# The first layer's mixer: norm factor applied to results, input in four loads, gate matmuls between projection tiles

### What does this kernel compute?

```
x_n  = x * rsqrt(mean(x*x) + eps) * g
proj = x_n @ w_in                      # gate half and xb half, 1024 each
gate = gelu(proj[..., :1024]);  xb = proj[..., 1024:]
xcat = concat([conv_buf, xb]);  xc = conv_b + sum(xcat[:, k:k+t] * conv_w[k] for k in range(4))
r = sigmoid(xc @ gate_a_w (8 blocks of 128) + gate_a_b);  i = sigmoid(xc @ gate_x_w + gate_x_b)
log_a = -8 * r * softplus(-lam)
h = scan(a = exp(log_a), b = sqrt(-expm1(2*log_a)) * i * xc)
y = (h * gate) @ w_out
x = x + y                              # then the norm and the channel mixer
```

### Which lines change?

- X comes in four loads with a semaphore each; XN is X times the gain, without the norm factor, and is made chunk by chunk as X lands.
- The squares are summed over the chunks on GpSimd, and one matmul behind the first `w_x` tile sums over the partitions. The norm factor RT is multiplied into the results as VectorE evacuates the `w_x` and `w_gate` tiles (before, ScalarE copied them).
- The convolution runs over one wide row (history, prompt and samples with their histories, CW = 312 columns) with four instructions per chunk in place of eight; RG, IG, T1 and T2 have that width too.
- The two gate matmuls of a chunk stand between the projection tiles, two tiles behind, in PSUM banks of their own (4 to 6).
- 1 - a^2 is computed as (exp(2z) + 1) * tanh(-z), in place of a logarithm, an exponential and a product.
- Scan and product with the gate go chunk by chunk, with the evacuations of the last gate tiles between them. The order of the small loads changes: `lru`, `hist`, `h0`, `wg` come before `ident`, `sel`, `iota`.

```diff
 sync:
-            sp.dma_start(X[:], a["x"]).then_inc(x_in, 16)
+            for k in range(X_LOADS):
+                part = slice(k * DC // X_LOADS, (k + 1) * DC // X_LOADS)
+                sp.dma_start(X[:, part, :], a["x"][:, part, :]).then_inc(x_in[k], 16)
 tensor:
-            pe.wait_ge(const_in, 16 * 4)
-            norm(0)
-            project("w_x", XN, come=(xn_ready, XN_MIX0))
-            pe.wait_ge(lru_in, 16 * 4)
-            for k in range(16):
...
-            project("w_gate", XN)
+            def gate_pair(c):
+
+                pe.wait_ge(xc_ready, c + 1)
+                for k in (2 * c, 2 * c + 1):
+                    if k >= 3:
+                        pe.wait_ge(gate_act, k - 2)
+                    pe.matmul(ps[4 + k % 3][:, 0:CW], wg[:, c + DC * (k % 2), :], XC[:, c, 0:CW],
+                              start=True, stop=True).then_inc(gate_done, 1)
+
+            for t in range(2 * DC):
+                mixer_tile(("w_x", "w_gate")[t // DC], t % DC)
+                if t == 0:
+                    pe.wait_ge(ones_ready, 1)
+                    pe.wait_ge(sum_ready, 1)
+                    pe.matmul(ps[7][:, 0:TOK], ones[:], SQ[:, 0, :], start=True, stop=True).then_inc(ss_done, 1)
+                if t == GATE_LAG:
+                    pe.wait_ge(lru_in, 16)
+                if GATE_LAG <= t <= DC:
+                    gate_pair(t - GATE_LAG)
+                if t == DC:
+                    gate_pair(DC - 1)
+            pe.wait_ge(const_in, 16 * 3)
             add_and_norm("w_out", Y, (y_ready, 0), 1)
 scalar:
+            square(0, X, lambda c: act.wait_ge(x_in[c * X_LOADS // DC], 16), decay)
+            for k in range(2 * DC):
+                c = k // 2
+                dst, bias = ((RG, C_GA), (IG, C_GX))[k % 2]
+                act.wait_ge(gate_done, k + 1)
+                act.activation(dst[:, c, 0:CW], ps[4 + k % 3][:, 0:CW], ACT.Sigmoid,
+                               bias=lru[:, bias + c:bias + c + 1]).then_inc(gate_act, 1)
+            act.wait_ge(z_ready, DC)
+            act.activation(T1[:, :, 0:CW], RG[:, :, 0:CW], ACT.Tanh, scale=-1.0)
+            act.activation(T2[:, :, 0:CW], RG[:, :, 0:CW], ACT.Exp, scale=2.0).then_inc(at_ready, 1)
...
             for c in range(DC):
+                act.wait_ge(proj_evac, EVAC["w_gate"] + c + 1)
                 act.activation(GATE[:, c, :], GATE[:, c, :], ACT.Gelu_apprx_tanh).then_inc(gate_ready, 1)
 vector:
-            inv_rms(0, D)
-            scaled(XN, X, G_MIX0, DC, xn_ready)
+            for c in range(DC):
+                dve.wait_ge(x_in[c * X_LOADS // DC], 16)
+                dve.tensor_scalar(XN[:, c, :], X[:, c, :], gains[:, G_MIX0 + c:G_MIX0 + c + 1], None, ALU.mult)\
+                    .then_inc(xn_ready, 1)
...
+            inv_rms(0, D)
...
+            def evacuate_x(c):
+
+                dve.wait_ge(proj_done, PLAIN["w_x"] + c + 1)
+                dve.tensor_tensor(XB[:, c, HIST:HIST + SEQ], ps[c % SLOTS][:, 0:SEQ], RT[:, 0:SEQ], ALU.mult)
...
+            for c in range(1, DC):
+                evacuate_x(c)
+                conv(c)
+                if c > GATE_LAG:
+                    gate_inputs(c - GATE_LAG - 1)
+            for c in range(DC - GATE_LAG - 1, DC):
+                if c == DC - 1:
+                    evacuate_gate(0)
+                ins = gate_inputs(c)
+            link(ins)
+            evacuate_gate(1)
...
+            evacuate_gate(4)
             for c in range(DC):
-                ins = dve.tensor_tensor_scan(LH[:, c, :], LA[:, c, :], LB[:, c, :], 0.0, ALU.mult, ALU.add)
-            link(ins)
-            for c in range(DC):
+                link(dve.tensor_tensor_scan(LH[:, c, :], LA[:, c, :], LB[:, c, :], 0.0, ALU.mult, ALU.add))
+                if c in (2, 4, 6):
+                    evacuate_gate(4 + c // 2)
                 dve.wait_ge(gate_ready, c + 1)
                 dve.tensor_tensor(Y[:, c, 0:SEQ], LH[:, c, 0:SEQ], GATE[:, c, 0:SEQ], ALU.mult)
 pool:
+            pool.wait_ge(sq_ready, 1)
+            for c in range(1, DC):
+                pool.wait_ge(sq_ready, c + 1)
+                ins = pool.tensor_tensor(SQ[:, 0, :], SQ[:, 0, :], SQ[:, c, :], ALU.add)
...
+            ins.then_inc(sum_ready, 1)
```

More of the change, by code:

```diff
@@ L84 @@
 XBW = HIST + SEQ + DB * (HIST + DS)
+CW = XBW - HIST
+X_LOADS = 4
+GATE_LAG = 2
 SCW = SEQ + DB * (1 + DS)
@@ L150, in build @@
         RVF = at("RVF", NX + 2720, [P, TOK])
-        XN = at("XN", 25600, [P, DC, TOK])
         XB = at("XB", 0, [P, DC, XBW])
[L153 to L169, removed]
+        XC = at("XC", 2520, [P, DC, XBW])
+        RG = at("RG", 5040, [P, DC, XBW])
+        IG = at("IG", 7560, [P, DC, XBW])
+        T1 = at("T1", 10080, [P, DC, XBW])
+        T2 = at("T2", 12600, [P, DC, XBW])
+        LA = at("LA", 15120, [P, DC, SCW])
+        LB = at("LB", 17488, [P, DC, SCW])
+        LH = at("LH", 19856, [P, DC, SCW])
+        GATE = at("GATE", 22224, [P, DC, TOK])
+        Y = at("Y", 24528, [P, DC, TOK])
+        wg = at("wg", 26832, [P, 2 * DC, P])
+        XN = at("XN", 28880, [P, DC, TOK])
+        hist = at("hist", 31184, [P, DC, DB, HIST])
+        h0 = at("h0", 31376, [P, DC, DB])
+        lru = at("lru", 31440, [P, NLRU])
+        SP = at("SP", 31504, [P, 10, DC])
+        HS = at("HS", 31584, [P, DC, 1 + DB])
+        CV = at("CV", 31656, [P, DC, (1 + DB) * HIST])
         HB = at("HB", 0, [P, P, SEQ])
@@ L273, in build @@
         raw_full = [sem(f"raw_full{s}") for s in range(SLOTS)]
-        x_in, const_in, lru_in, sk_in, mla_in, out_dma = map(sem, (
-            "x_in", "const_in", "lru_in", "sk_in", "mla_in", "out_dma"))
+        x_in = [sem(f"x_in{k}") for k in range(X_LOADS)]
+        gains_in, const_in, lam_in, lru_in, sk_in, mla_in, out_dma = map(sem, (
+            "gains_in", "const_in", "lam_in", "lru_in", "sk_in", "mla_in", "out_dma"))
+        sum_ready, gate_done, gate_act = map(sem, ("sum_ready", "gate_done", "gate_act"))
         page_in = [sem(f"page_in{x}") for x in range(4)]
@@ L315, in build @@
         n = 0
-        for name, k in [("w_x", 8), ("gates", 16), ("w_gate", 8), ("w_out", 8), ("kv", 4), ("w_dq", 4),
+        for name, k in [("w_x", 8), ("w_gate", 8), ("w_out", 8), ("kv", 4), ("w_dq", 4),
                         ("w_uq", 8), ("q_lat", 4), ("v_up", 1), ("w_o", 8)]:
@@ L327, in last_use, with wide_samples @@
             return proj_done, PLAIN[phase] + k + 1
+        def wide_samples(t):
+            return t[:, :, HIST + SEQ:XBW].rearrange("p c (b t) -> p c b t", b=DB)[:, :, :, 0:DS]
         block = ctx.enter_context(nc.Block())
@@ L619, in experts, with mixer_tile @@
                         .then_inc(y_turned, 1)
-            pe.wait_ge(const_in, 16 * 4)
-            norm(0)
-            project("w_x", XN, come=(xn_ready, XN_MIX0))
-            pe.wait_ge(lru_in, 16 * 4)
-            for k in range(16):
[L627 to L631, removed]
-            project("w_gate", XN)
+            def mixer_tile(phase, t):
+                full(phase, t // SLOTS, t % SLOTS)
+                p = EVAC[phase] + t
+                if p >= SLOTS:
+                    pe.wait_ge(proj_evac, p - 3)
+                for c in range(DC):
+                    if phase == "w_x" and t == 0:
+                        pe.wait_ge(xn_ready, XN_MIX0 + c + 1)
+                    mm = pe.matmul(ps[t % SLOTS][:, 0:TOK], raw[t % SLOTS][:, c * P:(c + 1) * P], XN[:, c, :],
+                                   start=c == 0, stop=c == DC - 1)
+                mm.then_inc(proj_done, 1)
+            def gate_pair(c):
[18 more added lines that the diff above has]
+            pe.wait_ge(const_in, 16 * 3)
             add_and_norm("w_out", Y, (y_ready, 0), 1)
@@ L1033, in experts @@
                     act.activation(YT[:, 0, half * 512:(half + 1) * 512], ps[4 + 2 * half][:], ACT.Copy).then_inc(yt_act, 1)
-            for t, name in ((gains, "gains"), (ident, "ident"), (sel, "sel"), (iota, "iota")):
-                act.dma_start(t[:], a[name]).then_inc(const_in, 16)
-            for t, name in ((lru, "lru"), (hist, "hist"), (h0, "h0"), (wg, "wg")):
-                act.dma_start(t[:], a[name]).then_inc(lru_in, 16)
-            square(0, X, lambda c: act.wait_ge(x_in, 16))
@@ L1041, in _ @@
[L1041 to L1045, removed]
-            act.wait_ge(hist_ready, 1)
-            for c in range(DC):
[L1049 to L1068, removed]
@@ L1071, in _, with decay @@
-            act.wait_ge(z_ready, 1)
+            act.dma_start(gains[:], a["gains"]).then_inc(gains_in, 16)
+            for t, name in ((lru, "lru"), (hist, "hist"), (h0, "h0")):
+                act.dma_start(t[:], a[name]).then_inc(lam_in, 16)
+            act.dma_start(wg[:], a["wg"]).then_inc(lru_in, 16)
+            for t, name in ((ident, "ident"), (sel, "sel"), (iota, "iota")):
+                act.dma_start(t[:], a[name]).then_inc(const_in, 16)
+            def decay():
+                act.wait_ge(lam_in, 16 * 3)
```

(87 more changed lines are left out.)

### Where does the old version spend its time?

One profiled execution on the slowest core, in us unless ns is written; L12 is line 12 of the kernel. 1 busy time (PEld: TensorE's weight loads), 2 busy tenths in 40 slices (PEclk: granted clock), 3 DMA queues, 4 the chain that ended last, 5 costly groups with the idle time before them and its releaser, 6 DMA issues.

```text
span 2039.6 us, 38874 instructions
## 1 busy us (share of the span) xinstructions
PE 1987.0 (97%) x11886; PEld 1727.3 (85%) x11886; DVE 1460.8 (72%) x3414; ACT 1007.0 (49%) x2094; POOL 893.8 (44%) x736
## 2 busy tenths in 40 slices
PE   7999999999999999999898899999999999999998
PEld 5789999999998888888665589999999998888886
DVE  4434997688878887886315234996788878887887
ACT  2635557444455555555114235557444455555554
POOL 0036998776672221220000046998766761212220
PEclk9999999999999999999999899999999999999999
DMA  4244555444449897886925154555444458988884
GB/s 164 96 168 133 189 183 182 156 144 144 142 147 320 313 310 253 296 295 196 352 92 186 34 174 142 181 184 183 151 142 142 143 173 312 309 306 261 296 290 155
DMA packets 118037, 410.00 MB, mean 201 GB/s; under 512 B 14738, under 2 KB 15922, under 8 KB 117074
## 3 DMA queue, kind: packets, MB, share of 16 engines
q1 hardware_dynamic: 95232, 333.75, 46.8%
q0 software_dynamic: 18432, 67.12, 11.2%
q10 hardware_dynamic: 4306, 8.34, 1.1%
HBM read 407.37 MB, written 1.66 MB: 201 GB/s over the span
## 4 chain that ended last, share of the span: by engine, by line
PE 60%; issue 24%; POOL 14%; DMA 1%; POOLq 0%; DVE 0%; ACT 0%; ACTq 0%; DVEq 0%
PE ps L567 32%; POOL lo L1756 14%; PE ps L528 12%; PE ps L530 6%; PE ps L541 6%; PE ps L456 1%; PE ps L455 1%; PE ps L457 1%; DMA wg<-in_wg 1%; POOLq L1755 0%; POOLq L1760 0%; ACT rows L1026 0%; DVE XT L1497 0%; ACTq L1036 0%; PE ps L598 0%
## 5 line engine op out<-in xcount | busy, mean ns | idle before, releaser
L1756 POOL TENSOR_TENSOR lo<-raw,hi 128x512 fp32r<-128x512 f32 x576 | 741.8, 1291 | 471.5 <-ACT hi L881 432.7
L881 ACT ACTIVATE hi<-raw 128x512 fp32r<-128x512 f32 x1088 | 654.5, 624 | 438.5 <-PE ps L530 243.3
L567 PE MATMUL ps<-hi,WH 128*128 128x512 f32 x1024 | 398.7, 389 | 0.0
L567 PE MATMUL ps<-lo,WH 128*128 128x512 f32 x1024 | 398.4, 389 | 0.0
L567 PE MATMUL ps<-hi,WL 128*128 128x512 f32 x1024 | 398.4, 389 | 0.0
L528 PE MATMUL ps<-XHL,hi 128*128 128x512 f32 x1056 | 383.3, 402 | 0.0
L1453 DVE TENSOR_TENSOR lo<-raw,hi 128x512 fp32r<-128x512 f32 x512 | 331.8, 688 | 0.7 <-ACT hi L881 0.7
L530 PE MATMUL ps<-XHL,lo 128*128 128x256 f32 x1056 | 295.9, 280 | 0.0
L456 PE MATMUL ps<-XHL,hi 128*128 128x256 f32 x992 | 281.5, 284 | 0.0
L457 PE MATMUL ps<-XHL,lo 128*128 128x256 f32 x992 | 279.7, 282 | 0.0
L455 PE MATMUL ps<-XHL,hi 128*128 128x256 f32 x992 | 278.1, 280 | 0.7 <-POOL lo L1756 0.7
(11 more groups left out here) (298 smaller groups left out, 2808.8 us busy)
## 6 DMA issues: line engine op xcount, KB each, us to landing
raw<-in_stream SPq DMA_DIRECT2D x592, 512.0 KB, 3.4
pg<-in_pool SPq DMA_DIRECT2D x64, 320.0 KB, 5.5
SK<-in_sk ACTq DMA_DIRECT2D x2, 1024.0 KB, 7.9
X<-in_x SPq DMA_DIRECT2D x1, 1152.0 KB, 5.3
wg<-in_wg ACTq DMA_DIRECT2D x1, 1024.0 KB, 10.3
rows<-in_u_rows,SE POOLq DMA_INDIRECT x64, 5.3
rows<-in_v_rows,SE POOLq DMA_INDIRECT x64, 5.4
wukn<-in_wukn ACTq DMA_DIRECT2D x1, 1024.0 KB, 5.9
```

What stands on the lines that cost most here:

```text
L567: mm = pe.matmul(ps[4 + 2 * half + nb][:], w[s % 2][:, t], x[k % 4][:], start=first and n == 0, stop=last and n == 2, skip_group_check=True)
L881: act.activation(hi[k % 4][:], raw[s][:, half * HALF:(half + 1) * HALF], ACT.Copy)\
L1756: pool.tensor_tensor(lo[k % 4][:], raw[k // 2][:, half], hi[k % 4][:].bitcast(F32), ALU.subtract)\
```

### How fast was the old version?

| what | value |
|---|---|
| median of three runs | 2043.22 us (2042.1 to 2044.87) |
| profiled execution, its own time | 2041.39 us |
| span of the profile | 2039.6 us |
| mean granted TensorE clock | 0.989 of full speed |
| TensorE busy | 1987.0 us (97%) |
| VectorE / ScalarE / GpSimd busy | 72% / 49% / 44% |
| TensorE busy, 0 to 10 us | 0.00 us |
| TensorE busy, 10 to 20 us | 6.61 us |
| TensorE busy, 90 to 100 us (granted clock) | 7.02 us (0.71) |

### What was expected?

TensorE was taken to set the pace: start 8.5 plus 62.4, 8.4, 0.5 and about 3 ends the projections near 83, the first output tile near 87, 15 us earlier; the rest shifts, giving 2028 us, range 2022 to 2034.

### What happened to the run time?

Run time went down by 0.72%.

The median fell from 2043.02 us (2042.1 to 2044.87, four runs; the 2043.22 above is the median of three of them) to 2029.59 us (2024.26 to 2030.47, four runs): ratio 0.9928, 95% interval 0.9909 to 0.9946. The profiled execution took 2030.47 us, its span is 2028.7 us and its mean granted clock 0.990.

The account below looks back on a forecast made before the run.

Parts of the forecast that it names:

- The main cause, as forecast.: First layer's mixer: TensorE sets the pace, starts earlier and does not pause; first output-projection tile ends 15 us earlier.
- First tile at 8.5: First projection tile: needs only gained chunks and the first weight tile, queued behind X; starts at 8.5, before at 21.04.
- About 3 us for a slow first tile: Projections: an allowance of about 3 us on top of sixteen tiles at 3.9 us, for slow matmuls in the first tile.
- 62.4 + 8.4 + 0.5 + 3: Projections from 8.5 to near 83: sixteen tiles 62.4, gate matmuls 8.4, one norm matmul 0.5, slow first tile about 3.
- Off TensorE's path, the norm factor has to be there before the third tile ends: First projection: TensorE no longer waits for the norm factor, which must be ready before the third tile ends.
- The danger the forecast named: VectorE's per-chunk work delays gate matmuls and scan; Y near 95 again, kernel about 2043 us; within 0.2%: chance 0.03.
- The LB product at about 70, the last Y near 86, no pause: Scan's chain: LB product from 84.10 to about 70, last Y near 86, output projection starts near 83 without a pause.
- The pause costs about 3 us more in slow matmuls: Output projection before the change: first tile took 7.2 us for 3.9 of work after about 3 us without work.
- All that follows shifts along: Behind the first output-projection tile: everything hangs on it and moves with its end, 15 us earlier than 102.02.

### Why was the prediction right, and which of its steps was not?

The forecast was 2028 us with a range of 2022 to 2034, and 15 us gained by the end of the first tile of the output projection (`w_out`); measured were 2029.59 us and 12.67 us. That the time came within 1.6 us while the gain fell short by 2.3 is partly luck: the second layer's attention, which the change does not touch, took between 218 and 225 us in the traces.

**The main cause, as forecast.** The kernel gained because TensorE, which sets the pace of the first layer's mixer, started earlier and then did not pause. The first projection tile no longer waited for the norm factor and started at 12.40 and not at 21.04 us (8.64 us); the pause of 2.98 us ahead of the output projection went away, and with it 3.14 us of slow matmuls behind it; the projections themselves took 2.09 us longer. That sums to 12.67, the amount by which the last result of the output projection moved (131.61 to 118.94). With the norm factor waited for again, the start moved back by 5.34 us and that last result by 4.69; so the start counts almost one to one. The other 3.30 us of the 8.64 do not hang on that wait: with the squares added on GpSimd and one matmul in place of eight, the norm's sum itself ended at 14.23 and not at 17.27 us.

**"First tile at 8.5": the term that was mis-sized.** The forecast took the landing times of the kernel before, where X came in one load (5.3 us) and weight tiles took a median 6.4 us, and let the first tile start at 8.5. It started at 12.40, waiting for its weights. The split of X into four loads, a part of the change, is what moved it: with X in one load and all else as changed, the first tile started at 7.73 and the last output-projection result came at 114.57, 4.37 us before that of the changed kernel. Of the 4.67 us at the start, 1.46 are issue (the first weight tile is issued at 2.66 and not at 1.20, behind three more issues); most of the rest is the share of the transfer engines. Between 4 and 8 us SyncE's queue, with X and the weights, moved 0.63 MB in 304 packets and ScalarE's 0.68 MB in 349; with one load 1.50 MB in 322 packets against 0.12 MB in 323. Nearly equal counts of packets, unequal bytes: smaller packets of X gave ScalarE's queue, which had come to `wg` (1 MB of gate weights), half of the bandwidth. With X in four loads and `wg` issued at 8.51 us instead of 2.62, the first tile started at 9.91, so 2.49 of the 4.67 us were regained; with the 1.46 of issue that leaves 0.7 us that no run tells apart. The first X chunks had landed by 3.83 us, as the split intended, but TensorE could not use them before the weights came.

**"About 3 us for a slow first tile".** It took 5.78 us to the sum matmul instead of 3.88, so 1.9 us; with X in one load it was 6.09, with `wg` issued late 6.74, with the scans again ahead of all gelus and products 6.93. Its matmul records ran 0.69 to 0.85 us each, 0.41 later. In the changed kernel's trace the rows of the granted clock begin, at 1.00, only at 16.07 us, where the records shorten; what the clock was ahead of that is not on record. In the kernel before the norm matmuls, from 10.66 us, were the slow ones, and its first projection tile was not. The forecast of 62.4 + 8.4 + 0.5 + 3 for the projections, 74.3, compares with 72.87 measured, so this part of the sum was 1.4 us too long and hid part of the miss at the start.

**"Off TensorE's path, the norm factor has to be there before the third tile ends".** It was: the reciprocal ended at 21.8 us, the first convolution at 24.6, and the first gate matmul ran at 26.43, behind the third tile, with no wait. VectorE then waited four times, up to 1.5 us, for a projection tile. The danger the forecast named, that the work interleaved on VectorE would hold up the gate matmuls and the scan, did not come.

**"The LB product at about 70, the last Y near 86, no pause".** The LB product (the input of the scan) started at 70.93, the last product of scan and gate (Y) ended at 87.68, and the output projection started behind the last gate tile without a wait, since Y's chunks come in the order in which it takes them. The forecast put this down to the scan's chain alone. In the kernel before, the wait that ended last was another: the scans had ended at 92.19, and VectorE waited 1.93 us more for the first gelu, which stood behind ScalarE's copy of the last gate tile and a table load of 1.28 us. With all scans first and the gelus behind the last gate tile again, the pause came back at 1.88 us. So the order by chunk is needed to remove the pause; the shorter decay chain alone does not. Whether the order alone would do it, with the old decay chain, was not tested.

**"The pause costs about 3 us more in slow matmuls".** The forecast read this from the first output-projection tile of the kernel before (7.2 us for 3.9). It holds for that pause, but not for every pause. With the old order of scans, gelus and products, and a pause of 1.88 us, the granted clock stayed at 1.00 and the tile ran at full pace. With the gelu's table load (1.28 us) put back into that pause as well, it was 3.27 us, the clock was 0.92 and 0.74 in the 5 us stretches from 85 and 90 us, and the first tile took 5.84 us and not 4.08. In the kernel before, with 2.98 us, it was 0.50 from 95 to 100 us: the lower of the clock's two levels, 1.2 GHz of 2.4. Yet the same kernel's pause of 3.77 us ahead of its first projection tile left the clock at 1.00 and the tiles behind it at 3.89 us each. So length alone does not decide, and what else does stays open; what was lost (3.14 and 1.76 us) is about half of the time at half clock (6.8 and 3.4 us). The Trainium skill, page "TensorE: Matmul & The Clock Gate", section "Part 1: The HAM clock gate (the "warmup" mystery)", names these two levels and says that the lower one is the default, which activity lifts; the slow tiles behind the pauses of 2.98 and 3.27 us agree, while the pause of 3.77 us did not bring the lower level. The early evacuation of the gate tiles by VectorE had a share of its own: ScalarE, freed of the copies, loads gelu's table before the last gate tile is there, and with that load put back into the pause it was 1.39 us longer.

**"All that follows shifts along".** It did: 842.5 to 842.8 us from the last output-projection result to the second layer's shared-KV projection in seven traces, and 842.6 to 842.7 behind the attention. Between them the attention took 224.3 us in the changed kernel's trace and 222.7 before, 218.1 to 225.4 over all, with a granted clock of 0.93 to 0.96; hence a span only 10.9 us shorter for a mixer 12.67 us shorter, and medians 13.4 apart. Why the clock there differs from trace to trace stays open.

### What carries over to other kernels?

When an input is split so that work can begin with its first part, look for the last thing that this work waits for: here it was the weight tile behind the input on the same queue, and the split delayed it by 4.67 us. Landing times read from one shape and order of loads need not hold for another when two queues are busy; count packets and bytes of each queue in the stretch. And a pause of the engine that sets the pace costs more than its length if the clock falls in it (here 3.14 and 1.76 us more, and nothing more behind two other pauses), so look at the granted clock behind a pause before you price it, and at what can be taken out of it, as the activation's table load here.

### What did the runs show of the hardware?

Two queues with work shared the transfer engines by packets, not by bytes: 304 against 349 packets and 0.63 against 0.68 MB with small packets, 322 against 323 packets and 1.50 against 0.12 MB with large ones on one side. TensorE's granted clock stayed at 1.00 through pauses of 1.88 us and, in the kernel before, 3.77 us; it fell to half with pauses of 2.98 and 3.27 us, for about 6.8 and 3.4 us, with 3.14 and 1.76 us lost in the matmuls behind them. An activation's table load (1.28 us) ran ahead of the wait for the activation's input, at 71.75 us for gelus at 86.79, when ScalarE had no other work between; in the kernel before, where it copied the last gate tile first (91.86), the load came behind the copy, at 92.29.
